# A two-layer mixer and mixture-of-experts trunk: the first sixteen weight units come as converted copies by SyncE's queue, more experts are converted, ScalarE stores the last row tiles

## The chip, the cores and the metric

The kernel runs on one Trainium2 chip, on 8 cores, each with 2048 tokens and 128 more ahead of them (17 row tiles of 128). Every core runs the same program on its own tokens and does not talk to the others. The metric is the device time of the slowest core, in microseconds (us); lower is better.

## The reference, cut to what matters

```
for l in range(2):
    mix = hybrid_mixer(x, ...)                  # in-projection, gating, conv, out-projection
    x = layer_norm(alpha * x + mix)
    ffn = grouped_moe(x, ...)                   # 16 experts, each token goes to 2 of them
    x = layer_norm(alpha * x + ffn)

# grouped_moe, for the two experts e of a token and their gates:
h = silu(t @ w_gate[e]) * (t @ w_up[e])         # 1024 -> 512
out += gate * (h @ w_down[e])                   # 512 -> 1024
```

All inputs and the output are float32. The matmuls of the experts run in bf16.

## The kernel before, in words

A layer has two stages. The **mixer stage** goes over nine blocks (one row tile, then eight of two; `step` and, for the last block, `last_step`, in each engine's program). It ends with the routing: VectorE works out, for each token, its two slots among 16 x 384 (`route_pick`, `route_slots`), GpSimd writes token number and gate to these slots in the DRAM tensor `gd` with indirect DMAs (`scatter_slots`, L1764), and `counts` writes a flag that says whether an expert has more than 384 tokens. Each engine then reads the flag (`value_load`), and jumps over a long fallback that is not run here. ScalarE loads `gd` into `gseg` (L1015), TensorE transposes it, VectorE copies it to `tcol` and `gcol` (L1039).

The **expert stage** goes over 16 experts. For each, GpSimd gathers 3 tiles of 128 rows of `x1b` (the layer's input in bf16) by `tcol` with indirect DMAs (`gather`, L1775), TensorE transposes them (`row_trans`, L608), and multiplies (`expert_up`, `expert_down`, L368). The results are added to the rows of `x1d` by indirect DMAs (`scatter_add`, L1787). On GpSimd the gathers of expert x + 2 come ahead of the scatter-adds of expert x, and those ahead of the loads that `take_unit` issues for x.

The weights of an expert are three **units** (gate, up, down) of 128 x 4096. In SBUF a unit is 1 MB in bf16, and there are 16 slots for units; unit u goes to slot u % 16. Units 0 to 15 (experts 0 to 4 and the gate unit of expert 5) go to slots that the mixer still uses for other things until its last block, each with its own time (`slot_free`): slots 1 and 0 first, then 3, 6 to 9 and 2, then 4 and 5 when the last out-projection is done, and 10 to 15 when all is stored. Later units wait until the expert that used the slot is done (`unit_free`). A unit comes in one of two ways:

- **direct**: GpSimd issues a DMA that reads 2 MB of float32 from the input and writes 1 MB of bf16 into the slot (`load_unit`, L1672). These DMAs go through GpSimd's queue (q0 in the profile), the one that all indirect DMAs use.
- **converted**: during the mixer stage GpSimd issues a DMA from the float32 input to a bf16 copy in DRAM, `wst` (`convert`, L1705). Later SyncE copies 1 MB from `wst` into the slot (`staged`, L1971) through its own queue (q1). Each such copy waits until the copy six before it has landed, and all of them wait for the layer's conversions (`S.wc`).

`STAGED` names the eight experts (in the order in which they are done) whose 24 units are converted: 4, 5, 7, 8, 10, 11, 13, 14. GpSimd issues one conversion at each of three places of a step; 24 of them in layer 0's steps, in layer 1 (whose first block is short and issues none) 21 there and 3 in the last step. The units 0 to 11 are direct: ten of them are issued within GpSimd's `last_step` by `take_slot`, among its small operations and the `scatter_slots` of the last two groups of tiles, and units 10 and 11 behind the gathers of experts 0 and 1. In the expert stage the units of experts 6, 9, 12 and 15 are direct. In layer 0 the six units of the next layer's projection weights follow on the same queue.

SyncE also loads the row tiles and stores each finished one to `x1d` in float32 (L1946) and, after ScalarE's `xb_cast`, to `x1b` in bf16 (L1952). After the flag it copies units 12 to 15 and loads parameters.

```
                take_slot(l, 2)
                take_slot(l, 8)
                take_slot(l, 9)
                ln1_rstd(l, b, 0)
                ln1_rstd(l, b, 1)
                scatter_slots(l, GROUPS[-2])
                take_slot(l, 4)
                take_slot(l, 5)
                scatter_slots(l, GROUPS[-1])
```

Of the kernel before, what the change touches and what calls it, by code (L numbers as in the profile page):

```python
# [17 lines left out]
NE = 16  # L18
# [19 lines left out]
STAGED = (4, 5, 7, 8, 10, 11, 13, 14)  # L38
# [44 lines left out]
def tile_no(b, j):  # L83
    return BLK[b][0] + j
# [27 lines left out]
def build_program():  # L112
# [4 lines left out]
    wst = [[nc.dram_tensor("wst%d_%d" % (l, u), [128, 4096], BF16).ap() for u in range(3 * len(STAGED))] for l in LAYERS]  # L117
# [24 lines left out]
    with ExitStack() as es:  # L142
# [151 lines left out]
        STN = {u: n for n, u in enumerate(u for u in range(3 * NE) if u // 3 in STAGED)}  # L294
# [9 lines left out]
        for key, slot in USES.items():  # L304
            if key[0] != "u" or key[2] not in STN:
                per[slot] += 16
                UN_N[key] = per[slot]

        def un(key):
            if key not in UN_N:  # L310
                n = STN[key[2]] + len(STN) * key[1]
                return S.us[n % NUS], 16 * (n // NUS + 1)
            return S.un[USES[key]], UN_N[key]
# [461 lines left out]
        def act_program(e):  # L775
# [129 lines left out]

            def last_step(l):
                b = NBLK - 1
                tanh_g(l, b, 0)
                tanh_g(l, b, 1)
                gn_tanh(l, b - 1)  # L910
                tanh_g(l, b, 2)
                tanh_g(l, b, 3)
                xb_cast(l, b - 2, 1)
                r_copy(l, b - 2, 1, 3)
                square(l, b, 0)
                gelu_v(l, b, 0)
                gelu_v(l, b, 1)
                xb_cast(l, b - 1, 0)
# [7 lines left out]
                xb_cast(l, b - 1, 1)  # L926
                r_copy(l, b - 1, 1, 2)
                r_copy(l, b, 0, 2)
                xb_cast(l, b, 0)
                r_copy(l, b, 1, 0)  # L930
                xb_cast(l, b, 1)
                r_exp(l, GROUPS[-1])
# [718 lines left out]
        def pool_program(e):  # L1651
# [51 lines left out]
            def convert(l, k):  # L1703
                u = [u for u in STN if STN[u] == k][0]
                e.dma_start(out=wst[l][k].rearrange("p (a b) -> p a b", a=2),  # L1705
                            in_=usrc(l, u).rearrange("p (a b) -> p a b", a=2)).then_inc(S.wc, 16)

# [83 lines left out]
            def step(l, b):  # L1791
                p1 = b >= 1 and full(l, b - 1)
                p2j1 = b >= 2 and full(l, b - 2) and BLK[b - 2][1] == 2
                if p1:
                    gn_affine(l, b - 1)
                if p2j1:
                    ln1_rstd(l, b - 2, 1)
                for cc in range(4):
                    gate_affine(l, b, cc)
                head_copy(l, b)  # L1800
                if not full(l, b):
                    for j in tiles(b + 1):
# [8 lines left out]
                convert(l, 3 * (b - l) + 1)  # L1811
                if p1:
                    ln1_rstd(l, b - 1, 0)
                gate_mix(l, b)
                convert(l, 3 * (b - l) + 2)
                for g in GRP[l]:
                    if g[-1] == b - 3:
                        scatter_slots(l, g)

            def take_slot(l, s_):  # L1820
                slot_free(w, l, s_)
                load_unit(l, s_)

            def last_step(l):
# [13 lines left out]
                take_slot(l, 3)  # L1838
                ln1_rstd(l, b - 1, 1)
                gn_affine(l, b)  # L1840
                take_slot(l, 6)
                take_slot(l, 7)
                gate_mix(l, b)
                take_slot(l, 2)
                take_slot(l, 8)
                take_slot(l, 9)
# [3 lines left out]
                take_slot(l, 4)  # L1850
                take_slot(l, 5)
# [14 lines left out]
            def take_unit(l, u):  # L1866
                if u < 3 * NE:
                    if u // 3 not in STAGED:
# [21 lines left out]
            for l in LAYERS:  # L1890
# [17 lines left out]
                load_unit(l, 10)  # L1908
                load_unit(l, 11)
# [16 lines left out]
        def sp_program(e):  # L1926
# [40 lines left out]
            def staged(l, u):  # L1967
# [3 lines left out]
                e.dma_start(out=units[u % NU], in_=wst[l][STN[u]]).then_inc(s_, 16)  # L1971
# [41 lines left out]
            for l in LAYERS:  # L2013
# [10 lines left out]
                for b in range(NBLK):  # L2024
# [23 lines left out]
                for u in STN:  # L2048
# [84 lines left out]
```

## Time and profile before

| | |
|---|---|
| time, median of 3 runs | 1869.04 us (1865.19 to 1872.45) |
| the profiled execution's own time | 1891.51 us |
| its span (slowest core, core 2) | 1889.9 us |
| spans of the cores | 1860.6 to 1889.9 us |
| busy PE / DVE / ACT / POOL | 69% / 43% / 28% / 32% |
| chain that ended last | PE 43%, DMA 25%, DVE 12%, issue 8%, POOL 5% |
| in the chain: gathers, scatters to gd | 17%, 4% |
| GpSimd's queue (q0) | 164.11 MB, 55.6% of 16 DMA engines' time |
| SyncE's queue (q1) | 112.98 MB, 20.2% |
| conversions, direct loads (with projections), copies from wst | 48, 60, 48 |

PE is TensorE, PEld its weight loads, DVE VectorE, ACT ScalarE, POOL GpSimd, SP SyncE. The times of the rows are us from the start of the span. A DMA's size is counted on the side that it writes. The mixer stages lie at about 40 to 520 and 970 to 1424 us, the expert stages at 578 to 945 and 1485 to 1812 us.

### The profile page before, as it was taken

The page shows a single profiled execution, that of the slowest core. Times are in us where ns is not written, and L with a number is a line of the kernel's source. Part 1 is how long each engine was busy: PE and PEld are TensorE (multiplying, and loading weights), DVE is VectorE, ACT ScalarE, POOL GpSimd, SP SyncE. Part 2 cuts the span into 40 slices and gives each one's busy share as a digit, 9 for nine tenths or more (in the row PEclk, how much of TensorE's full clock was granted, in tenths as well). Part 3 has the DMA queues.
Part 4 walks back from the last instruction along what each step waited for, and adds up shares of the span by engine and source line. Part 5 has one row for each costly group of instructions (what it writes and reads, how often), then busy time and mean ns, then how long its engine had stood idle before and what let it go on. Part 6 is the DMA issues. An engine that isn't in the chain of part 4 may idle for free.

```text
span 1889.9 us, 28270 instructions; the slowest of 8 cores (1860.6 to 1889.9 us)
## 1 busy us (share of the span) xinstructions
PE 1301.1 (69%) x9554; PEld 927.6 (49%) x9554; DVE 816.3 (43%) x1870; ACT 524.1 (28%) x799; POOL 611.8 (32%) x722
## 2 busy tenths in 40 slices
PE   2888988998406576694829999799750576568840
PEld 2666766775304353463417677577630344345520
DVE  3636555455512121233265666666552122122228
ACT  0334333332002121231213333333310122123225
POOL 4222324223414342352223322423332333344321
PEclk8899998998657887897859999999965797798975
DMA  7996544846598988999745566585999899898666
GB/s 152 150 140 136 129 107 93 126 90 147 105 143 168 223 193 185 220 169 184 130 115 79 123 124 123 85 123 101 134 189 95 185 221 200 197 218 169 125 146 265
DMA packets 63807, 283.76 MB, mean 150 GB/s; under 512 B 16998, under 2 KB 17318, under 8 KB 48272
## 3 DMA queue, kind: packets, MB, share of 16 engines
q0 software_dynamic: 34560, 164.11, 55.6%
q1 hardware_dynamic: 27664, 112.98, 20.2%
q10 hardware_dynamic: 1408, 4.39, 0.7%
q8 instruction: 103, 1.69, 0.4%
q14 instruction: 72, 0.59, 0.1%
HBM read 334.58 MB, written 135.17 MB: 249 GB/s over the span
## 4 chain that ended last, share of the span: by engine, by line
PE 43%; DMA 25%; DVE 12%; issue 8%; POOL 5%; ACT 3%; another core or an unknown queue 2%; DVEq 1%; POOLq 0%; SPq 0%; ACTq 0%
PE ps L368 40%; DMA arena<-x1b,tcol 17%; DVE arena L1028 4%; DMA gd<-gab,idxs 4%; ACT arena L779 2%; DMA x1d<-arena,tcol 2%; PE ps L608 2%; DVE rsc L1036 1%; DVE arena L1036 1%; POOL arena L1775 1%; PE ps L499 1%; DMA lnp<-b_spatial 1%; ACT L779 1%; POOL gd L1764 1%
## 5 line engine op out<-in xcount | busy, mean ns | idle before, releaser
L368 PE MATMUL ps<-arena 128*128 128x256 bf16 (+4 forms) x7284 | 1087.7, 310 | 117.7 <-DVE arena L1028 46.2
L368 PEld LDWEIGHTS ps<-arena 128*128 128x128 bf16 x7284 | 715.5, 101 | 447.2 <-issue 176.7
L779 ACT ACTIVATE arena<-ps 128x384 f32<-128x384 f32 (+2 forms) x242 | 150.0, 625 | 581.7 <-PE ps L368 245.5
L1787 POOL DMA_INDIRECT x1d<-arena,tcol x96 | 152.2, 1586 | 414.0 <-ACT arena L779 349.9
L1036 DVE TENSOR_TENSOR arena<-arena,ps 128x384 bf16<-128x384 f32 x128 | 70.7, 554 | 260.7 <-PE ps L368 219.4
L608 PE MATMUL ps<-identb,arena 128*128 128x128 bf16 x768 | 65.4, 251 | 166.6 <-DMA arena<-x1b,tcol 166.2
L779 ACT ACTIVATE arena<-arena 128x1024 bf16<-128x1024 f32 (+2 forms) x115 | 119.5, 1047 | 184.8 <-DVE arena L1028 137.9
L1039 DVE COPY arena<-ps 128x1024 bf16<-128x1024 bf16 (+1 forms) x115 | 79.1, 688 | 199.1 <-PE ps L608 186.0
L779 ACT ACTIVATE arena<-ps,pcol 128x256 bf16<-128x256 f32 (+4 forms) x208 | 86.1, 461 | 276.5 <-PE ps L368 223.0
L608 PEld LDWEIGHTS ps<-identb,arena 128*128 128x128 bf16 x768 | 56.4, 113 | 176.1 <-issue 174.3
L1775 POOL DMA_INDIRECT arena<-x1b,tcol x96 | 100.1, 1042 | 117.1 <-DVE gcol L1039 88.6
L779 ACT ACTIVATE arena<-ps,gcol 128x512 f32<-128x512 f32 x128 | 85.8, 686 | 123.6 <-PE ps L368 85.5
L1028 DVE SCALAR_TENSOR_TENSOR arena<-ps,pcol,arena 128x256 bf16<-128x256 f32 (+4 forms) x140 | 59.8, 465 | 117.5 <-POOL arena L1661 60.6
L1668 POOL TENSOR_TENSOR l1r<-l1mv,mhalf 128x1 f32<-128x1 f32 x33 | 30.2, 915 | 237.1 <-DVE l1mv L1032 230.8
L779 ACT ACT_TABLE_LOAD x40 | 51.3, 1283 | 187.5 <-PE ps L608 148.1
L368 PE MATMUL ps<-wr,arena 128*128 128x16 f32 x528 | 74.7, 285 | 31.5 <-DVE arena L1039 31.1
L368 PEld LDWEIGHTS ps<-wr,arena 128*128 128x128 f32 x528 | 73.8, 224 | 35.7 <-issue 35.5
L1032 DVE TENSOR_SCALAR arena<-ps,gcol 128x512 f32<-128x512 f32 x64 | 47.7, 750 | 84.7 <-PE ps L368 72.2
L597 PE MATMUL ps<-ident,gseg 48*128 48x48 f32 x2 | 0.7, 325 | 117.0 <-DMA gseg<-gd 117.0
L1764 POOL DMA_INDIRECT gd<-gab,idxs x66 | 66.7, 1011 | 26.2 <-issue 18.8
L1028 DVE SCALAR_TENSOR_TENSOR arena<-arena,ps 128x1024 f32<-128x1024 f32 x33 | 40.3, 1220 | 73.5 <-PE ps L368 73.5
L1756 POOL TENSOR_TENSOR arena<-arena 128x256 bf16<-128x256 f32 (+1 forms) x68 | 43.2, 654 | 85.4 <-DVE arena L1028 83.7
(133 smaller groups left out, 1063.6 us busy)
## 6 DMA issues: line engine op xcount, KB each, us to landing
arena<-wst SPq DMA_DIRECT2D x48, 1024.0 KB, 16.4
x1d<-arena SPq DMA_DIRECT2D x33, 512.0 KB, 3.3
wst<-w_gate POOLq DMA_DIRECT2D x16, 1024.0 KB
wst<-w_up POOLq DMA_DIRECT2D x16, 1024.0 KB
wst<-w_down POOLq DMA_DIRECT2D x16, 1024.0 KB
arena<-w_up POOLq DMA_DIRECT2D x16, 1024.0 KB, 25.3
arena<-w_gate POOLq DMA_DIRECT2D x16, 1024.0 KB, 13.8
arena<-w_down POOLq DMA_DIRECT2D x16, 1024.0 KB, 35.6
```

Of the source, the lines that this page charges most:

```text
L368: return e.matmul(out, lhsT, rhs, start=start, stop=stop)
L608: ins = e.transpose(pt[:, q, :], xit[slot][:, q * 128:(q + 1) * 128], identb[:, :])
L779: return e.activation(out=out, in_=in_, func=func, **kw)
L1028: return e.scalar_tensor_tensor(out=out, in0=in0, scalar=scalar, in1=in1, op0=op0, op1=op1)
L1032: return e.tensor_scalar(out=out, in0=in0, scalar1=s1, scalar2=None, op0=op0)
L1036: return e.tensor_tensor(out=out, in0=in0, in1=in1, op=op)
L1039: return e.tensor_copy(out=out, in_=in_)
L1668: return e.tensor_tensor(out=out, in0=in_, in1=mhalf[:, 0:k], op=ALU.pow)
L1756: e.tensor_tensor(out=yT[b % 2][:, h, 0:n], in0=stt_t[h % 2][:, 0:n], in1=guT[:, h, 0:n], op=ALU.mult).then_inc(S.xm, 1)
L1764: e.indirect_dma_start(out=gd[l], out_offset=bass.IndirectOffsetOnAxis(ap=idxs_a[l][:, icol(b) + j, h:h + 1], axis=0), in_=gab_a[l][:, 2 * ...
L1775: e.indirect_dma_start(out=xit[slot], out_offset=None, in_=x1b, in_offset=bass.IndirectOffsetOnAxis(ap=tcol[:, q:q + 1], axis=0), bounds_c ...
L1787: e.indirect_dma_start(out=x1d, out_offset=bass.IndirectOffsetOnAxis(ap=tcol[:, q:q + 1], axis=0), in_=yot[slot], in_offset=None, bounds_c ...
```

## The change

What it does:

- All of units 0 to 15 are now converted units. In layer 0 the experts that stay direct are 6, 9, 12, 15, as before (12 experts, 36 units, are converted, 12 more than before). In layer 1 they are 6, 8, 10, 12, 14 (11 experts, 33 units, are converted, 9 more than before).
- GpSimd issues the conversions at the same three places of a step, now one or two at a time (`convert_some`), and all of them before the last step. Its `last_step` has no loads left, and its expert stage no longer begins with units 10 and 11.
- SyncE leaves its own last step out. It waits for the conversions, then copies units 1, 0, 3, 6, 7, 8, 9, 2, 4, 5 (`HEAD`) as their slots come free, ahead of the flag. After the flag it waits until all stores have landed (`mixed`), and copies units 10 to 15, where it copied 12 to 15.
- The stores of the last five row tiles move to ScalarE's `last_step` (`xb_out`): for each the store to `x1d`, the cast, a wait for the cast, the store to `x1b`.

The diff, cut:

```diff
-STAGED = (4, 5, 7, 8, 10, 11, 13, 14)
+DIRECT = ((6, 9, 12, 15), (6, 8, 10, 12, 14))
...
-        STN = {u: n for n, u in enumerate(u for u in range(3 * NE) if u // 3 in STAGED)}
+        STN = [num(u for u in range(3 * NE) if u // 3 not in DIRECT[l]) for l in LAYERS]
+        HEAD = (1, 0, 3, 6, 7, 8, 9, 2, 4, 5)
+        ST_ORDER = [(l, u) for l in LAYERS for u in HEAD + tuple(u for u in range(10, 3 * NE) if u in STN[l])]
+        ST_N = {key: n for n, key in enumerate(ST_ORDER)}
...
+            def xb_out(l, b, j):
+                i = tile_no(b, j)
+                slot, val = xb_at(l, b, j)
+                w.wait_ge(S.n1, N_T[l, b, j])
+                e.dma_start(out=x1d[i * 128:(i + 1) * 128, :], in_=xt_[i % NXT]).then_inc(S.xs[i % NXT], 16)
+                xb_cast(l, b, j)
+                w.wait_ge(S.xb, N_T[l, b, j])
+                e.dma_start(out=x1b[i * 128:(i + 1) * 128, :], in_=xbt[slot]).then_inc(S.xbs[slot], 16)
...
-                xb_cast(l, b - 2, 1)
+                xb_out(l, b - 2, 1)
...
+            def convert_some(l, b, part):
+
+                k = 3 * (b - l) + part
+                for n in range(len(STN[l]) * k // (24 - 3 * l), len(STN[l]) * (k + 1) // (24 - 3 * l)):
+                    convert(l, n)
...
-                convert(l, 3 * (b - l))
+                convert_some(l, b, 0)
...
-                if l > 0:
-                    for k in range(21, 24):
-                        convert(l, k)
-                take_slot(l, 1)
-                take_slot(l, 0)
...
-                take_slot(l, 4)
-                take_slot(l, 5)
...
-                load_unit(l, 10)
-                load_unit(l, 11)
...
-                for b in range(NBLK):
+                for b in range(NBLK - 1):
                     step(l, b)
...
-                b = NBLK - 1
-                for (b2, j) in ((b - 1, 1), (b, 0), (b, 1)):
-                    x1_store(l, b2, j)
-                    xb_store(l, b2, j)
+                w.wait_ge(S.wc, 16 * sum(len(STN[q]) for q in range(l + 1)))
+                for u in HEAD:
+                    slot_free(w, l, u)
+                    staged(l, u)
                 w.wait_ge(S.flag, l + 1)
...
-                w.wait_ge(S.wc, 16 * len(STN) * (l + 1))
-                for u in range(12, 16):
-                    staged(l, u)
+                mixed(w, l)
+                for u in range(10, NU):
+                    if u in STN[l]:
+                        staged(l, u)
```

How it moves instructions, at two places. First GpSimd in the last step of layer 0, from the last-but-one rstd to the flag (L1668 and L1680 are a reciprocal square root, L1756 and L1774 `gate_mix`, L1672 a direct load, L1764 and L1782 a scatter to gd). Before:

```order
L1668 TENSOR_TENSOR vr<-vr,mhalf 128x4 x2
L1672 DMA arena<-w_gate 128x4096
L1668 TENSOR_TENSOR l1r<-l1mv,mhalf 128x1
L1661 TENSOR_SCALAR arena<-arena,pcol 128x256 x4
L1672 DMA arena<-w_gate 128x4096
L1672 DMA arena<-w_up 128x4096
L1756 TENSOR_TENSOR arena<-arena 128x256 x4
L1672 DMA arena<-w_down 128x4096 x2
L1672 DMA arena<-w_gate 128x4096
L1668 TENSOR_TENSOR l1r<-l1mv,mhalf 128x1 x2
L1764 DMA gd<-gab,idxs 6144x2 x16
L1672 DMA arena<-w_up 128x4096
```

and two more rows: a second load (unit 5), then the last eight scatters. Now:

```order
L1680 TENSOR_TENSOR vr<-vr,mhalf 128x4 x2
L1680 TENSOR_TENSOR l1r<-l1mv,mhalf 128x1
L1673 TENSOR_SCALAR arena<-arena,pcol 128x256 x4
L1774 TENSOR_TENSOR arena<-arena 128x256 x4
L1680 TENSOR_TENSOR l1r<-l1mv,mhalf 128x1 x2
L1782 DMA gd<-gab,idxs 6144x2 x24
L1900 TENSOR_LOAD flag
```

All loads are gone from this stretch, and the 24 scatters stand together. Second SyncE at the end of layer 0's mixer. Before it had five pairs of stores ahead of the flag (the last two shown; L1946 and L1952):

```order
L1946 DMA x1d<-arena 128x1024
L1952 DMA x1b<-arena 128x1024
L1946 DMA x1d<-arena 128x1024
L1952 DMA x1b<-arena 128x1024
L2036 TENSOR_LOAD flag
```

Now ten copies stand there, after the last store that it keeps (the numbers are those of the converted copies in `wst`):

```order
L1951 DMA x1b<-arena 128x1024
L1970 DMA arena<-wst_1 128x4096
L1970 DMA arena<-wst_0 128x4096
L1970 DMA arena<-wst_3 128x4096
L1970 DMA arena<-wst_6 128x4096
L1970 DMA arena<-wst_7 128x4096
L1970 DMA arena<-wst_8 128x4096
L1970 DMA arena<-wst_9 128x4096
L1970 DMA arena<-wst_2 128x4096
L1970 DMA arena<-wst_4 128x4096
L1970 DMA arena<-wst_5 128x4096
L2035 TENSOR_LOAD flag
```

The five pairs are on ScalarE now, around its casts.

## Rows read from the trace of the kernel before

**Rows 1.** Chain that ended last, in order of time: start, us, what
```profile
531.26 31.70 DMA gd<-gab,idxs
563.03 9.34 DMA gseg<-gd
...
1433.17 40.45 DMA gd<-gab,idxs
1473.68 5.48 DMA gseg<-gd
```

**Rows 2.** Timeline of POOL, end of layer 0's mixer: start, us, engine, line, operation
```profile
407.05 0.58 POOL L1705 DMA_DIRECT2D wst<-w_down  x1
...
518.37 0.60 POOL L1672 DMA_DIRECT2D arena<-w_down  x1
...
531.26 0.97 POOL L1764 DMA_INDIRECT gd<-gab,idxs  x1 [0.30 <-issue]
574.08 1.07 POOL L1775 DMA_INDIRECT arena<-x1b,tcol  x1 [41.85 <-DVE gcol L1039]
```

**Rows 3.** Timeline of DVE, the flag and the first work behind it, both layers
```profile
521.73 0.15 DVE L1032 TENSOR_SCALAR flag<-flagf 128x1 int32<-128x1 f32 x1
537.48 0.91 DVE L1632 MEMSET arena<- 128x1024 bf16 x1 [15.60 <-issue]
...
1423.66 0.15 DVE L1032 TENSOR_SCALAR flag<-flagf 128x1 int32<-128x1 f32 x1
1446.16 0.91 DVE L1632 MEMSET arena<- 128x1024 bf16 x1 [22.36 <-issue]
```

**Rows 4.** Timeline of PE, where it waits for gathered rows
```profile
577.97 2.87 PE L608 MATMUL ps<-identb,arena 128*128 128x128 bf16 x24 [5.01 <-DMA arena<-x1b,tcol]
666.80 1.01 PE L608 MATMUL ps<-identb,arena 128*128 128x128 bf16 x8 [18.83 <-DMA arena<-x1b,tcol]
...
1484.55 1.01 PE L608 MATMUL ps<-identb,arena 128*128 128x128 bf16 x8 [4.81 <-DMA arena<-x1b,tcol]
```

**Rows 5.** Windows: us, busy PE, PEld, DVE, ACT, POOL, then PEclk, DMA share, GB/s
```profile
534.00:560.00 26.00, 0.00 (x0) 0.00 (x0) 5.47 (x6) 0.00 (x0) 0.00 (x0) 0.50 1.01 154
560.00:580.00 20.00, 2.48 (x21) 2.15 (x22) 1.01 (x3) 0.00 (x0) 4.70 (x5) 0.50 0.52 145
600.00:800.00 200.00, 136.22 (x921) 85.75 (x919) 42.47 (x68) 46.19 (x75) 73.57 (x62) 0.85 0.94 206
1484.00:1760.00 276.00, 197.05 (x1399) 131.08 (x1400) 63.92 (x102) 71.41 (x114) 109.27 (x93) 0.85 0.94 198
```

**Rows 6.** By line, issue to landing: L1775 (gathers), then L1971 (copies from wst)
```profile
DMA to landing us min/median/max: 3.5/21.3/54.4
...
DMA to landing us min/median/max: 10.4/16.4/33.8
```

**Rows 7.** DMA queue, stretch 240 to 300 (three conversions): packets, MB, share
```profile
q0 software_dynamic: 148, 3.15, 31.5%
```

**Rows 8.** DMA queues, stretch 460 to 480 (direct loads), then 760 to 820 (copies)
```profile
q0 software_dynamic: 455, 3.33, 89.5%
...
q1 hardware_dynamic: 864, 6.29, 33.2%
```

**Rows 9.** Timelines of SP, ACT and DVE on core 4, layer 1
```profile
1443.43 6.50 SPq L1971 DMA_DIRECT2D arena<-wst  x4
...
1450.75 0.37 ACTq L1015 DMA_DIRECT2D gseg<-gd  x1
...
1466.70 0.21 DVE L1039 CAST tcol<-ps 128x48 int32<-128x48 f32 x1 [16.37 <-PE ps L598]
```

**Rows 10.** Line L1952 (store to x1b by SP): duration of the issue, ns
```profile
L1952 SPq DMA_DIRECT2D x1b<-arena x33: 319/320/4814, 113.6 to 1404.2; - x33
```

**Rows 11.** Timeline of ACT, its last routing step; then the waits of 90 to 115
```profile
506.95 1.28 ACT L779 ACT_TABLE_LOAD   x1 [4.85 <-DVE rsc L1036]
...
DVE arena L1028 <- DMA lnp<-ln_b: 8.9, 1, 8.9
```

More of the change, by code:

```diff
@@ L116, in build_program @@
     gd = [nc.dram_tensor("gd%d" % l, [NSLOT, 2], F32).ap() for l in LAYERS]
-    wst = [[nc.dram_tensor("wst%d_%d" % (l, u), [128, 4096], BF16).ap() for u in range(3 * len(STAGED))] for l in LAYERS]
+    wst = [[nc.dram_tensor("wst%d_%d" % (l, u), [128, 4096], BF16).ap() for u in range(3 * (NE - len(DIRECT[l])))] for l in LAYERS]
     def din(name, shape):
@@ L304, in build_program @@
         for key, slot in USES.items():
-            if key[0] != "u" or key[2] not in STN:
+            if key[0] != "u" or key[2] not in STN[key[1]]:
                 per[slot] += 16
@@ L310, in un @@
             if key not in UN_N:
-                n = STN[key[2]] + len(STN) * key[1]
+                n = ST_N[key[1], key[2]]
                 return S.us[n % NUS], 16 * (n // NUS + 1)
@@ L917, in last_step @@
                 gelu_v(l, b, 1)
-                xb_cast(l, b - 1, 0)
+                xb_out(l, b - 1, 0)
                 square(l, b, 1)
@@ L925, in last_step @@
                 gn_tanh(l, b)
-                xb_cast(l, b - 1, 1)
+                xb_out(l, b - 1, 1)
                 r_copy(l, b - 1, 1, 2)
                 r_copy(l, b, 0, 2)
-                xb_cast(l, b, 0)
+                xb_out(l, b, 0)
                 r_copy(l, b, 1, 0)
-                xb_cast(l, b, 1)
+                xb_out(l, b, 1)
                 r_exp(l, GROUPS[-1])
@@ L1703, in convert @@
             def convert(l, k):
-                u = [u for u in STN if STN[u] == k][0]
+                u = [u for u in STN[l] if STN[l][u] == k + 1][0]
                 e.dma_start(out=wst[l][k].rearrange("p (a b) -> p a b", a=2),
                             in_=usrc(l, u).rearrange("p (a b) -> p a b", a=2)).then_inc(S.wc, 16)
+            def convert_some(l, b, part):
+                k = 3 * (b - l) + part
+                for n in range(len(STN[l]) * k // (24 - 3 * l), len(STN[l]) * (k + 1) // (24 - 3 * l)):
+                    convert(l, n)
             def gate_affine(l, b, cc):
@@ L1810, in step @@
                         ln2_rstd(b + 1, j)
-                convert(l, 3 * (b - l) + 1)
+                convert_some(l, b, 1)
                 if p1:
@@ L1814, in step @@
                 gate_mix(l, b)
-                convert(l, 3 * (b - l) + 2)
+                convert_some(l, b, 2)
                 for g in GRP[l]:
@@ L1818, in step @@
                         scatter_slots(l, g)
-            def take_slot(l, s_):
-                slot_free(w, l, s_)
-                load_unit(l, s_)
             def last_step(l):
@@ L1837, in last_step @@
                 v_rstd(l, b, 1)
-                take_slot(l, 3)
                 ln1_rstd(l, b - 1, 1)
                 gn_affine(l, b)
-                take_slot(l, 6)
-                take_slot(l, 7)
                 gate_mix(l, b)
-                take_slot(l, 2)
-                take_slot(l, 8)
-                take_slot(l, 9)
                 ln1_rstd(l, b, 0)
@@ L1867, in take_unit @@
                 if u < 3 * NE:
-                    if u // 3 not in STAGED:
+                    if u // 3 in DIRECT[l]:
                         unit_free(w, l, u - NU)
@@ L1970, in staged @@
                     w.wait_ge(s_, n - 16)
-                e.dma_start(out=units[u % NU], in_=wst[l][STN[u]]).then_inc(s_, 16)
+                e.dma_start(out=units[u % NU], in_=wst[l][STN[l][u] - 1]).then_inc(s_, 16)
             def fallback(l):
@@ L2047, in sp_program @@
                     ln_load(l2b_bc, l2b_d[1], S.lnl2)
-                for u in STN:
+                for u in STN[l]:
                     if u >= NU:
```

## The prediction, made before the change was run

> **What bounds the kernel now.** I read the chain of waits first. Between the mixer and the expert stage of each layer it runs through two DMAs, the last scatter to gd and the load of gseg [rows 1]: the scatter issued at 531.3 lands 31.7 us later, in layer 1 40.4 us later. The timeline of POOL says why [rows 2]: the direct loads of units 4 and 5 were issued up to 518.4, just ahead of the last eight scatters on the same queue, and these are done in order. Meanwhile TensorE does nothing. From the flag (521.9) to the first row transposes (578.0) it is 56.1 us, in layer 1 from 1423.8 to 1484.6, 60.7 us [rows 3, 4].
>
> Then I read the windows by stage [rows 5]. In the expert stages the 16 DMA engines are 94% busy and TensorE only 68% to 71%; it waits for gathered rows, up to 18.8 us at a time, where the gathers stand behind a pair of direct loads (there are four such pairs in either layer; [rows 4] has the first wait of layer 0). So two things can shorten the kernel: an earlier start of the expert stage, and less DMA work in it.
>
> Prices of a unit in time of all 16 engines: a conversion 31.5% of 60 us for three, 6.3 us [rows 7]; a direct load 89.5% of 20 us for 3.33 MB, 5.4 us a MB and 5.6 us for 1.05 MB; a copy from wst 33.2% of 60 us for 6.29 MB, 3.3 us a unit [rows 8].
>
> **The change part by part.**
>
> *The scatters without loads ahead (a gain).* With no load on GpSimd's queue the last scatter should land as fast as the fastest indirect DMA here, 3.5 us [rows 6]. That takes 28.2 us from layer 0 and 36.9 from layer 1 [rows 1].
>
> *What is late next: the jump past the fallback.* VectorE goes on 15.6 us after the flag in layer 0 and 22.4 in layer 1 [rows 3], that is at 537.5 and 1446.2, while the scatter would have landed at 534.8 and 1436.7. The instructions behind the jump have to be fetched by the same DMA engines, which direct loads kept full then; without these I take 0 lost in layer 0 (ends 0 and 3) and 3 in layer 1 (ends 0 and 9.5).
>
> *The gseg load and the first gathers beside six copies (a cost).* Before, gseg came after four copies were through and took 9.3 and 5.5 us [rows 1]. Now SyncE issues units 10 to 15 at about the same moment. The nearest row is core 4, where gseg was issued right behind four copies: 15.9 us until tcol was written [rows 9]. I take it: 6.6 us lost in layer 0, 10.4 in layer 1; the ends are 0 and twice as much. The first gathers took 3.9 us (574.1 to 578.0) [rows 2, 4]; six copies of 1.05 MB at 206 GB/s [rows 5] take some 31 us, so the gathers meet the second half of them. I take 4 us a layer, with ends of 0 and of the stage's median of 21.3 us [rows 6], 17 more. The Trainium skill (DMA: Bandwidth & Descriptors, Queues, rings and completion order) says that each DMA engine goes round-robin between queues packet by packet; by that the 48 KB of gseg would wait for a few packets only, and both terms would be near 0. Core 4's row speaks against it; what it would give is rival C below.
>
> *Units 10 and 11.* Two direct loads, 11.2 us of engine time, leave the queue ahead of expert 2's gathers; two copies, 6.6 us, come on the other queue. In a stage with 94% busy engines that is worth up to 4.6 us a layer; I take 3, as part of it falls where the engines were half idle (52%, [rows 5]). The ends are 0 and 4.6.
>
> *Layer 1's fifth direct expert (a cost).* Three units come direct instead of copied, 3 x 2.3 = 6.9 us more work of the engines in a full stage, and there are five pairs of loads ahead of gathers instead of four. I take 8; the ends are 0, if it falls into the 6% of the engines' time that is free, and 18.8, one more wait as in [rows 4].
>
> *21 more conversions in the mixer stages.* They are 36 x 6.3 = 227 us on the queue of layer 0 with some 380 us for it, 33 x 6.3 = 208 in 350 us of layer 1. On GpSimd a further conversion costs its 0.6 us of issue [rows 2], 12 us over the steps of layer 0, on an engine that is busy 32% of the span. I take 0. The other end is the one wait of the mixer that ends with a DMA, 8.9 us for the norm's weights [rows 11]: doubled, 9 us. SyncE's first copy waits for all conversions; these were issued up to 407 [rows 2], and with some five of 6.3 us still queued they are in DRAM by 440. The ten early copies (33 us of engines) must only be in by expert 0, which is over 110 us later, so a late conversion queue costs nothing until it is some 60 us late.
>
> *Ten stores by ScalarE in each last step.* An issue is 0.32 us [rows 10]; five pairs with the wait for the cast between them are some 4 us a layer, in a step where ScalarE is mostly idle, and its last function there, the routing's exponential, waits 4.85 us for VectorE [rows 11]. I take 0. The other end is a mechanism of its own (rival D).
>
> Sum: layer 0 gives 28.2 - 0 - 6.6 - 4 + 3 = 20.6; layer 1 gives 36.9 - 3 - 10.4 - 4 + 3 - 8 = 14.5. Together 35 us. The profiled execution took 1891.5 us, 1.2% over the median of the runs, 1869.0; the sum is against 1891.5, and scaled by 0.988 it is 35 us less than the median as well: **1834 us**.
>
> **The rivals.**
>
> *A: only work that vanishes counts.* The engines are full from 534 to 560 (share 1.01) and then for the whole stage [rows 5]; an earlier gather merely stands in a longer line, and the stage ends when its DMA work is done. Then the gain is the work that leaves the time behind 518: four direct loads (4, 5, 10, 11), 22.4 us, against two copies, 6.6, is 15.8 a layer, less 6.9 in layer 1: 24.7 us, scaled 24, so 1845 us. For it speaks the 94%; against it the 20 us from 560 on with a share of 0.52, which can be filled. The Trainium skill (same page, Issuing engines are not separate DMA queues) says as much: another issuing engine saves only issue time, since all run on the same 16 engines.
>
> *B: the copies crowd out the short transfers.* SyncE's copies took up to 33.8 us to land [rows 6], and six are in flight now. If gseg has to wait for most of them (some 25 us over 9.3 in layer 0, 28 over 5.5 in layer 1) and the gathers take 6 more, the early scatter is eaten: 28.2 - 25 - 6 + 3 = 0 and 36.9 - 28 - 6 + 3 - 8 = -2. Then nothing changes: 1870 us. Against it: core 4 needed 15.9 [rows 9].
>
> *C: more than forecast.* The short transfers pass between the copies (25 us more, the two terms at 0), and the jump costs nothing (3): 35 + 28 = 63, scaled 62, so 1807 us. For it: gseg took 9.3 us beside parameter loads.
>
> *D: slower, by ScalarE's issues.* The issue of a store to x1b took 4.8 us at worst [rows 10], when the engines were full. ScalarE now issues 20 such DMAs, some of them next to the ten early copies, and everything behind them on ScalarE (squares, roots, copies for the router) is on the way to the flag. It decides once an issue takes over 1.8 us (35 / 20) beyond the slack; at 3.2 us each it is 64 us lost against 35 gained: 1869 + 29 = 1898 us. Against it: the median is 0.32 us, and direct loads were in flight in the last step before as well.
>
> **How the numbers follow.** Chances: the forecast 0.45, A 0.2, B 0.1, C 0.2, D 0.05. No change means within 0.5% (9.3 us), about what a measurement of this kernel can tell. The forecast, A and C are faster, B is no change, D is slower: 0.85, 0.1 and 0.05. All bounds at once would reach from 1796 (C with 4.6 for units 10 and 11 and no cost of the fifth expert, 11 us more) to over 1900; 8 in 10 is from **1802 to 1860**, from just beyond C to past A, halfway to B.
>
> **What the changed profile would show.** The scatter to gd lands within 5 us of its last issue, or that step is wrong. From the flag to the first row transposes it takes 38 us in layer 0 (56.1 - 17.6) and 41 in layer 1 (60.7 - 19.5); near 56 and 60 is B, near 31 in both is C. The span from first transposes to the end of the stage stays, within 5 us, what it was in layer 0 (A: it grows by 5 or more) and grows by some 5 in layer 1, with five long waits of TensorE for rows. ScalarE's stores have issues of 0.3 us, and the mixer stages keep their length; if they are longer by over 5 us each, the conversions or the stores (D) cost what I put at 0. A chain of waits that runs through a copy from wst into expert 0 or 1 would mean that the early copies are late, which I exclude.

## The result, and the profile after

The changed kernel is slower: 1965.46 us (median of 4 runs) against 1870.74 us of the kernel before beside it, a ratio of 1.046 (95% interval 1.039 to 1.053). That is not the quotient of the two medians (1.051): the ratios, here and below, leave out executions in which the cores of one die had a lower granted clock and took longer (here one of 1993.77 us, of e5 one of 1929 us). I had forecast 1834 us. Its slowest core is core 1, from which the rows below are.

I split every core's span at marks of its trace and took medians over the eight cores. A **mixer** ends at the write of the flag (layer 1's begins at the first norm of its row tiles), a **gap** runs from there to the first row transposes, and a **stage** to TensorE's last matmul in it. In us:

| | mixer 0 | gap 0 | stage 0 | mixer 1 | gap 1 | stage 1 |
|---|---|---|---|---|---|---|
| before | 528.7 | 49.2 | 362.7 | 463.5 | 57.5 | 322.3 |
| after | 591.3 | 40.5 | 357.9 | 502.1 | 42.8 | 335.0 |
| difference | +62.6 | -8.7 | -4.8 | +38.6 | -14.7 | +12.7 |

They add up to +86 us, and 4.6% of 1870.7 is 86; as the profiled execution of the kernel before was a long one (1891.5 us), part of that agreement is chance. The gaps became shorter, as forecast, and the two mixer stages, which I had left unchanged, are 101 us longer.

The chain of waits of after (start, us, what) answers to [rows 1]:

```profile
135.86 56.20 another core or an unknown queue
...
252.09 48.38 DMA arena<-x
...
604.24 13.96 DMA gd<-gab,idxs
618.27 7.51 DMA gseg<-gd
...
1522.25 16.12 DMA gd<-gab,idxs
1538.44 6.85 DMA gseg<-gd
```

The last scatters land after 14.0 and 16.1 us instead of 31.7 and 40.4 on core 2 before: that part works, though not down to the 5 us that I had named. VectorE's jump is no hindrance either (timeline of DVE, core 1; it answers to [rows 3]):

```profile
595.09 0.15 DVE L1044 TENSOR_SCALAR flag<-flagf 128x1 int32<-128x1 f32 x1
603.53 0.91 DVE L1644 MEMSET arena<- 128x1024 bf16 x1 [8.30 <-issue]
```

And the first row transposes come 39.3 us after the flag ([rows 4] of before, on core 2: 56.1), at

```profile
634.56 1.01 PE L611 MATMUL ps<-identb,arena 128*128 128x128 bf16 x8 [8.20 <-DMA arena<-x1b,tcol]
```

 But in the chain two pieces of some 50 us are new, and both lie in layer 0's mixer. The waits of 100 to 600 (engine, tile, line, what it waited for: us, times, longest) give one of them its name:

```profile
ACT arena L782 <- DMA arena<-x: 105.3, 4, 56.3
```

Before, the same entry was 4.1 us. L782 is the line of ScalarE's helper (L779 before), and the operation that waits is the first one on a fresh row tile: the mixer waits for its input. The line of the row tiles' loads (L1940 after, then L1941 before), who waited for it and how long its DMAs took:

```profile
who waited for it (us, times):
  ACT arena L782: 105.3, 4
  DVE l2st L1235: 54.2, 3
...
DMA to landing us min/median/max: 3.7/21.5/83.6
```

```profile
who waited for it (us, times):
  ACT arena L779: 4.1, 1
...
DMA to landing us min/median/max: 3.6/6.4/61.7
```

A row tile of 512 KB took 21.5 us in the median, where it had taken 6.4. The DMA queues of 120 to 180 of after (packets, MB, share of the 16 engines) show against what it stood:

```profile
q0 software_dynamic: 295, 6.46, 97.3%
q1 hardware_dynamic: 290, 0.87, 4.6%
```

q0 carries only conversions here, q1 the row tiles. Both moved the same number of packets, 295 and 290: one from each in turn. A packet of q0 held 22 KB on average, one of q1 3 KB. (The packets include small ones, of 4 bytes; of q0 197 were of 32 KB and held an engine for 4.7 us each in the mean.) So while q0 always has a packet waiting, q1 moves 1 byte for 7 of q0's. The Trainium skill (DMA: Bandwidth & Descriptors, Queues, rings and completion order) says that each engine goes round-robin between its queues packet by packet; these two counts agree. In the kernel before the same stretch reads

```profile
q0 software_dynamic: 206, 4.65, 57.8%
q1 hardware_dynamic: 1326, 4.03, 21.5%
```

While q0 pauses, q1 moves freely: 1326 packets, not 290. The windows (us; busy PE, PEld, DVE, ACT, POOL; PEclk, DMA share, GB/s) of after and then of before show what it means for the engines:

```profile
100.00:200.00 100.00, 50.09 (x409) 38.85 (x407) 23.13 (x56) 19.79 (x30) 16.46 (x27) 0.76 0.94 126
200.00:300.00 100.00, 87.55 (x673) 66.34 (x671) 53.99 (x164) 30.81 (x44) 26.76 (x40) 0.93 0.92 118
```

```profile
100.00:200.00 100.00, 88.61 (x701) 68.44 (x699) 50.70 (x149) 35.82 (x55) 25.62 (x40) 0.95 0.78 130
200.00:300.00 100.00, 89.25 (x701) 67.39 (x700) 55.42 (x162) 36.04 (x53) 28.99 (x42) 0.97 0.52 117
```

From 100 to 200 TensorE did 409 matmuls instead of 701. The DMA share says 0.94 instead of 0.78 while the GB/s hardly differ (126, 130): the engines are held for longer, not used for more. After those waits the granted clock was 0.76 in this stretch, where it was 0.95.

### The profile page after: what moved, and what is told of

The parts are those of the page before. It is cut to its first block, busy times and chain, and to the rows that moved or that the text cites. A ratio compares the mean times of both kernels' runs of the same rounds, so it can differ in the third digit from the quotient of the medians.

```text
span 1967.0 us, 28324 instructions; the slowest of 8 cores (1940.8 to 1967.0 us)
## 1 busy us (share of the span) xinstructions
PE 1332.1 (68%) x9554; PEld 941.6 (48%) x9554; DVE 816.1 (41%) x1870; ACT 522.9 (27%) x799; POOL 612.5 (31%) x722
## 4 chain that ended last, share of the span: by engine, by line
PE 37%; DMA 26%; DVE 11%; issue 8%; another core or an unknown queue 7%; POOL 5%; ACT 4%; DVEq 1%; SPq 0%; POOLq 0%; ACTq 0%
PE ps L371 33%; DMA arena<-x1b,tcol 15%; DVE arena L1040 4%; ACT arena L782 3%; DMA arena<-x 2%; DMA lnp<-ln_b 2%; DMA x1d<-arena,tcol 2%; PE ps L611 2%; DMA gd<-gab,idxs 2%; DVE rsc L1048 1%; DMA lnp<-b_spatial 1%; ACT L782 1%; PE ps L502 1%; DVE arena L1048 1%
## 5 line engine op out<-in xcount | busy, mean ns | idle before, releaser
L371 PE MATMUL ps<-arena 128*128 128x256 bf16 (+4 forms) x7284 | 1110.8, 314 | 112.8 <-DVE arena L1040 40.6
L782 ACT ACTIVATE arena<-ps 128x384 f32<-128x384 f32 (+2 forms) x242 | 150.1, 625 | 570.6 <-PE ps L371 237.0
L782 ACT ACTIVATE arena<-arena 128x1024 bf16<-128x1024 f32 (+2 forms) x115 | 119.8, 1048 | 323.3 <-DVE arena L1040 179.8
L611 PE MATMUL ps<-identb,arena 128*128 128x128 bf16 x768 | 67.9, 257 | 149.0 <-DMA arena<-x1b,tcol 148.1
L782 ACT ACTIVATE arena<-ps,pcol 128x256 bf16<-128x256 f32 (+4 forms) x208 | 85.8, 461 | 256.1 <-PE ps L371 198.7
L611 PEld LDWEIGHTS ps<-identb,arena 128*128 128x128 bf16 x768 | 59.3, 116 | 158.2 <-issue 156.8
L782 ACT ACTIVATE arena<-ps,gcol 128x512 f32<-128x512 f32 x128 | 85.7, 686 | 120.7 <-PE ps L371 89.9
L395 PE MATMUL ps<-identb,arena 128*128 128x128 bf16 x272 | 23.9, 256 | 122.1 <-ACT arena L782 122.1
L1680 POOL TENSOR_TENSOR l1r<-l1mv,mhalf 128x1 f32<-128x1 f32 x33 | 30.4, 922 | 238.5 <-DVE l1mv L1044 232.2
L1774 POOL TENSOR_TENSOR arena<-arena 128x256 bf16<-128x256 f32 (+1 forms) x68 | 43.2, 654 | 143.9 <-ACT arena L782 86.1
L1044 DVE TENSOR_SCALAR arena<-ps,gcol 128x512 f32<-128x512 f32 x64 | 47.6, 750 | 81.2 <-PE ps L371 68.3
L395 PEld LDWEIGHTS ps<-identb,arena 128*128 128x128 bf16 x272 | 20.6, 116 | 124.0 <-issue 123.9
L1782 POOL DMA_INDIRECT gd<-gab,idxs x66 | 66.6, 1009 | 36.3 <-DVE gab L1048 19.2
## 6 DMA issues: line engine op xcount, KB each, us to landing
arena<-x1d SPq DMA_DIRECT2D x25, 512.0 KB, 10.9
```

Source lines behind the costliest of these rows:

```text
L371: return e.matmul(out, lhsT, rhs, start=start, stop=stop)
L395: ins = e.transpose(pt[:, q, :], xct[j][:, q * 128:(q + 1) * 128], identb[:, :])
L611: ins = e.transpose(pt[:, q, :], xit[slot][:, q * 128:(q + 1) * 128], identb[:, :])
L782: return e.activation(out=out, in_=in_, func=func, **kw)
L1044: return e.tensor_scalar(out=out, in0=in0, scalar1=s1, scalar2=None, op0=op0)
L1774: e.tensor_tensor(out=yT[b % 2][:, h, 0:n], in0=stt_t[h % 2][:, 0:n], in1=guT[:, h, 0:n], op=ALU.mult).then_inc(S.xm, 1)
```

## The experiments

All ratios are against the kernel before on the same chip: 1871 us beside after, 1882 beside e1 to e4, 1870 beside e7 and e8, 1864 beside e9 to e11. So the times of different groups compare by their ratios only. They are from three timed rounds (e1 to e4) or five (e7 to e11); e5 and e6 have none. Theory **T**: the number of conversions makes the mixers longer, since their queue no longer runs empty. In the form in which I put it down before e1, it says more: the row tiles starve because their small packets take turns with the conversions' large ones. The rivals are named with each run. This is the table they rest on (same marks; conversions per layer):

| | conversions | mixer 0 | gap 0 | stage 0 | mixer 1 | gap 1 | stage 1 | us | ratio |
|---|---|---|---|---|---|---|---|---|---|
| before | 24, 24 | 528.7 | 49.2 | 362.7 | 463.5 | 57.5 | 322.3 | | 1 |
| after | 36, 33 | 591.3 | 40.5 | 357.9 | 502.1 | 42.8 | 335.0 | 1965 | 1.046 |
| e1 | 36, 33 | 590.8 | 47.6 | 357.5 | 501.9 | 51.4 | 324.6 | 1983 | 1.054 |
| e2 | 36, 33 | 567.1 | 42.6 | 360.0 | 497.9 | 42.7 | 326.7 | 1945 | 1.037 |
| e3 | 24, 24 | 522.8 | 42.1 | 383.2 | 463.3 | 44.7 | 347.4 | 1907 | 1.015 |
| e4 | 36, 33 | 590.1 | 39.6 | 357.9 | 501.8 | 43.0 | 326.6 | 1968 | 1.048 |
| e7 | 24, 24 | 523.8 | 44.9 | 355.4 | 462.0 | 49.5 | 321.2 | 1866 | 0.997 |
| e8 | 28, 28 | 532.9 | 40.8 | 354.5 | 468.3 | 41.3 | 320.0 | 1860 | 0.994 |
| e9 | 32, 32 | 547.7 | 47.2 | 356.8 | 490.3 | 50.3 | 319.1 | 1919 | 1.028 |
| e10 | 30, 30 | 545.5 | 42.3 | 360.9 | 476.7 | 42.7 | 327.4 | 1893 | 1.015 |
| e11 | 26, 26 | 526.8 | 38.6 | 353.6 | 463.5 | 39.0 | 322.0 | 1846 | 0.991 |

The row "before" is of the profiled execution of 1891.5 us, some 20 us above the median. It reads high: e7, whose mixers do the same work and whose stages nearly so, has 5 us less in mixer 0 and 7 in stage 0. Sums of differences to that row come out 8 to 25 us more favourable than the ratios (after's alone does not); where two experiments are compared with each other this falls away. e3, e7, e8, e10 and e11 lie within 2% of the kernel before, on the side that their intervals say.

**e1, the kernel before with the conversions of after.** The additional 12 and 9 go to a tensor that nobody reads; everything else is as before, but that all conversions of layer 1 are issued within its steps (before, three came in the last step).

```diff
                 for n in range(total * k // (24 - 3 * l), total * (k + 1) // (24 - 3 * l)):
                     extra = min(n // 3, 12 if l == 0 else 9)
+                    if n % 3 == 2 and n < (36, 27)[l]:
+                        e.dma_start(out=wsx[l][extra]..., in_=usrc(l, extra)...).then_inc(S.wc, 16)
```

> The kernel before with nothing changed but 36 and 33 conversions instead of 24 and 24 (12 and 9 go to copies that nobody reads). Theory T (a conversion's 32 KB packets alternate one for one with the 4 KB packets of SyncE's row tiles on each DMA engine; once GpSimd's queue has no pause, the row tiles starve): the flag of layer 0 comes about 60 us later than before (589 instead of 529, median of the cores), layer 1's mixer takes about 38 us more (502 instead of 464), the whole is about 1965 us. Rival R1 (the early copies on SyncE's queue, its wait for the conversions, or ScalarE's stores hold the mixer up): the mixers keep their 529 and 464 us, the whole stays within 10 us of 1870.

Measured 1982.56 us, ratio 1.054 (1.050 to 1.058). Mixers of 590.8 and 501.9 against 591.3 and 502.1 in after: the conversions alone give the whole loss of the mixers, and R1 is refuted. Its queues from 120 to 180 moved equal numbers of packets again:

```profile
q0 software_dynamic: 276, 6.10, 92.9%
q1 hardware_dynamic: 276, 0.94, 5.4%
```

**e2, after with conversions in small packets.** The rows of `wst` are laid 4160 elements apart, so that no two rows in DRAM are adjacent.

```diff
-    ... nc.dram_tensor("wst%d_%d" % (l, u), [128, 4096], BF16).ap() ...
+    ... nc.dram_tensor("wst%d_%d" % (l, u), [128, 4160], BF16).ap()[:, 0:4096] ...
```

> The changed kernel with each row of the bf16 copies padded by 64 elements, so that a conversion is cut into packets of 8 KB instead of 32 KB; bytes read and written are the same. Theory T: a row tile's packet then waits for one of 8 KB (0.7 us instead of 3 to 5), the mixers come back to within 10 us of 529 and 464 us, and the whole is about 1965 - 62 - 38 = 1865 us or less. Rival R2 (the engines or the DRAM have no time left for 21 more conversions, whatever the size of a packet): the mixers stay over 570 and 490 us and the whole stays over 1940.

Measured 1945.48 us, 1.037 (1.029 to 1.045). The queues from 120 to 180:

```profile
q0 software_dynamic: 794, 5.75, 84.1%
q1 hardware_dynamic: 798, 2.38, 15.3%
```

The turns stay one to one (794, 798), the row tiles get 2.38 MB instead of 0.87, and layer 0's mixer gets 24 of its 63 us back, layer 1's 4 of 39. My expectation of 1865 missed, and what came is close to the rival R2, that the engines or the DRAM have no time left (over 570, 490 and 1940 us; measured 567, 498 and 1945). Packet size is a part of the cause, not the cause: a conversion took 84.1% of 60 us for 5.75 MB, 9.2 us a unit, so 36 of them still fill 331 us. The row tiles' median rose even, from 21.5 to 37.3 us, while the longest fell from 83.6 to 55.8 us: the median is not what the mixer's length follows.

**e3, after with 24 conversions.** Experts 6, 7, 9, 10, 12 to 15 are direct.

```diff
-DIRECT = ((6, 9, 12, 15), (6, 8, 10, 12, 14))
+DIRECT = ((6, 7, 9, 10, 12, 13, 14, 15), (6, 7, 9, 10, 12, 13, 14, 15))
```

> The changed kernel with experts 6, 7, 9, 10, 12, 13, 14, 15 direct in both layers, so that 24 units a layer are converted, as before; units 0 to 15 still come as copies. Theory T and R2: the mixers are back at 529 and 464 us within 5; the gap from the flag to the first gathered rows stays at 41 and 43 us (before 49 and 57.5); the expert stages pay for 12 and 9 more direct units, 2.3 us of the engines each, 28 and 21 us over 358 and 335. The whole is then about 1965 - 100 + 49 = 1910 us. Rival R1: the mixers stay long.

Measured 1907.10 us, 1.015 (1.011 to 1.019), as expected. Both mixers are back (522.8, 463.3) and the gaps stay short. The stages pay, 20.5 and 25.1 us more than before, since four more experts come by loads in a stretch whose engines were 94% busy [rows 5] and are now always busy:

```profile
620.00:780.00 160.00, 100.10 (x723) 67.79 (x721) 34.12 (x54) 36.72 (x60) 64.00 (x57) 0.83 1.00 189
```

**e4, after with the five pairs of stores back on SyncE**, put between the early copies in the order in which tiles and slots come free; ScalarE does the cast alone.

```diff
-                xb_out(l, b - 2, 1)
+                xb_cast(l, b - 2, 1)
...
+                    x1_store(l, b2, j)
+                    xb_store(l, b2, j)
```

> The changed kernel with the stores of the last five row tiles back on SyncE, between the early copies, and ScalarE's last step as before. If ScalarE's stores cost what my rival D feared, the whole falls by over 10 us; theory T says that it stays within 5 us of the changed kernel, 1960 to 1970.

Measured 1968.05 us, 1.048 (1.043 to 1.052), the same as after (1.046): ScalarE's stores cost nothing that shows. In after the issues of its stores to `x1d` took 326 to 347 ns, those to `x1b` 326 in the median and 3191 at worst:

```profile
L913 ACTq DMA_DIRECT2D x1d<-arena x10: 326/326/347, 490.8 to 1487.6; - x10
```

**e5 and e6, the additional conversions on some cores only.** The kernel before; the 12 and 9 conversions stand in a branch on an input that is 0 on cores 0 and 4. Nobody reads them or waits for them.

```diff
+                    which = e.value_load(hm[0:1, 0:1].bitcast(I32))
+                    with e.If(which > 0):
+                        e.memset(mhx[:, :], 0.0)
+                    with e.Else():
+                        e.dma_start(out=wsx[l][n]..., in_=usrc(l, n)...).then_inc(S.wx, 16)
```

That is e5, in which cores 0 and 4 convert more; in e6 the two branches are exchanged (the other six cores).

> The kernel before with its 24 conversions, and 12 and 9 more, that nobody reads, on cores 0 and 4 alone. If what starves the row tiles is inside a core (its 16 DMA engines, one packet of each queue in turn), cores 0 and 4 have their flag of layer 0 about 60 us later than before (589) and a mixer of about 500 us in layer 1, and the six others stay at 529 and 464. If it is the DRAM that all cores load together, the two gain most of it back, since six cores load it no more than before: under 20 and 15 us longer.

> The same extras on cores 1, 2, 3, 5, 6, 7 and none on 0 and 4. Inside a core: 0 and 4 stay within 5 us of 529 and 464, the six have 589 and 500. DRAM: cores 0 and 4 are longer too, by over 10 us.

The profiled executions took 1863.3 us (e5) and 1941.9 us (e6). End of layer 0's mixer and length of layer 1's, in us. "Neighbour" is the other core of the pair 0-1, 2-3, 4-5, 6-7:

| this core / neighbour | cores | mixer 0 | mixer 1 |
|---|---|---|---|
| without / without | e5: 2, 3, 6, 7 | 525 to 528 | 460 to 464 |
| without / with | e5: 1, 5; e6: 0, 4 | 523 to 526 | 461 to 466 |
| with / without | e5: 0, 4; e6: 1, 5 | 552 to 560 | 460 to 463 |
| with / with | e6: 2, 3, 6, 7 | 575 to 586 | 463 to 494 |

The same 36 conversions cost a core some 30 us in layer 0 and nothing in layer 1 if its neighbour runs 24, and some 55 and up to 31 if the neighbour runs 36 as well. Neither expectation came out whole: inside a core alone, all cores with more conversions would have shown 589 and 500; by a DRAM that all eight load together, cores 0 and 4 of e6 would have been longer. The queue of cores 1 and 2 of e6, from 120 to 420:

```profile
q0 software_dynamic: 1616, 28.32, 70.7%
```

```profile
q0 software_dynamic: 1534, 26.68, 78.4%
```

Core 1 (neighbour without) paid 7.9 us of the 16 engines' time for a conversion (212 us for 27.0 units of 1.05 MB), core 2 (neighbour with) 9.2 (235 for 25.4), and got fewer done. The others agree: 7.4 to 7.9 on the four cores of e5 and e6 whose neighbour was without, 9.1 to 9.3 on the four whose neighbour was with. So there are two causes: turns within a core, and something that the two cores of a pair share, which makes each conversion longer. What that is (the memory, or the way to it) these runs don't tell.

**e7, the kernel before with the last scatters ahead of the loads of units 4 and 5.** This is the first term of my sum alone.

```diff
                 scatter_slots(l, GROUPS[-2])
+                scatter_slots(l, GROUPS[-1])
                 take_slot(l, 4)
                 take_slot(l, 5)
-                scatter_slots(l, GROUPS[-1])
```

> The kernel before with one thing moved: units 4 and 5 are loaded behind the last eight scatters instead of ahead of them. No conversion is added. The part of my prediction on the scatters says that gseg is issued some 20 us after the flag instead of 35 (layer 0) and 43 (layer 1), so that the gap from flag to rows shrinks by 9 and 15 us as in the changed kernel, less some 5 for the two loads ahead of the first gathers: 10 to 20 us faster than before in all, ratio 0.990 to 0.995. Rival: the DMA work is the same, the expert stages take the gap back, ratio 1.00.

Measured 1865.82 us, 0.997 (0.995 to 1.000). The gaps became 4.3 and 8.0 us shorter, the time 5 us, where I had expected 10 to 20. Neither is near the 28.2 and 36.9 of my first term: with no load ahead of them on the queue the last scatters still took 15.0 and 21.5 us, and gseg 10.2 and 11.9:

```profile
534.64 15.01 DMA gd<-gab,idxs
549.72 10.18 DMA gseg<-gd
1413.36 21.46 DMA gd<-gab,idxs
1434.89 11.86 DMA gseg<-gd
```

What runs beside them is SyncE's copies behind the flag: GpSimd issues the last scatter some 9 us after the flag, and SyncE starts these copies at about that time. Two cores of e3 show the difference (timeline of SP, chain of the core). Core 4, where the copies start ahead of the last scatter, then core 7, where they start behind it:

```profile
522.29 7.45 SPq L1970 DMA_DIRECT2D arena<-wst  x6
525.76 23.98 DMA gd<-gab,idxs
```

```profile
540.23 9.62 DMA gd<-gab,idxs
540.26 7.68 SPq L1970 DMA_DIRECT2D arena<-wst  x6
```

In layer 1 it is 21.6 against 6.5 us, and the gaps of the two cores are 51.0 and 49.1 against 36.3 and 35.9. Over all cores and both layers of after, e2, e3, e4, e7, e8, e10 and e11, gseg is issued 4.6 to 12.1 us (median 7.3) after the last scatter in the 13 gaps where the first copy comes at least 1.5 us after that scatter, and 8.4 to 24.1 us (median 14.9) in the 98 where it comes ahead of it. So the scatters are slow beside the copies. No run held the copies back on purpose, so the gain from doing that is not measured.

**e8, e11, e9: the kernel before with 28, 26 and 32 conversions.** e8 converts units 4, 5, 10 and 11, e11 units 4 and 5, e9 units 2, 4, 5, 7 to 11. SyncE copies those below 10 after its stores, ahead of the flag, and waits for all stores before 10 to 15 (in e11 12 to 15). The stores stay on SyncE, and all conversions are issued within the steps. e11:

```diff
-        STN = {... for u in range(3 * NE) if u // 3 in STAGED)}
+        STN = {... for u in range(3 * NE) if u // 3 in STAGED or u in (4, 5))}
...
                 scatter_slots(l, GROUPS[-2])
-                take_slot(l, 4)
-                take_slot(l, 5)
                 scatter_slots(l, GROUPS[-1])
...
+                w.wait_ge(S.wc, 16 * len(STN) * (l + 1))
+                for u in (4, 5):
+                    slot_free(w, l, u)
+                    staged(l, u)
                 w.wait_ge(S.flag, l + 1)
```

> The kernel before, but units 4, 5, 10 and 11 are converted and copied by SyncE too (28 conversions a layer instead of 24), the other eight early units stay direct. Theory T: 28 conversions of some 9.5 us under load are 266 us of some 380, the queue still has pauses, the mixers stay within 8 us of 529 and 464; the gap shrinks by 9 and 15 us and the expert stages by up to 5 each. 15 to 30 us faster than before, ratio 0.984 to 0.992. If the mixers already grow by over 15 us each, the knee lies below 28.

> The kernel before with units 4 and 5 alone converted and copied by SyncE, 26 conversions a layer; units 10 and 11 direct behind the first gathers, as before. T (the gain of the kernel with four more copies is the scatters without loads ahead): gaps near 41, mixers within 3 us of before, 1858 to 1866 us, the same as with four. R (units 10 and 11 carry a part of it, as I predicted with 3 us a layer): expert stages of 362 and 322 instead of 354 and 320, 4 to 8 us slower than with four, 1864 to 1870 us.

> Thirty-two conversions a layer: the kernel before with units 2, 4, 5, 7, 8, 9, 10 and 11 converted and copied by SyncE. T (the queue of conversions has a limit; 28 cost each mixer 4 to 5 us, 36 cost layer 0 63 us and 33 cost layer 1 39 us): it lies between, layer 0's mixer near 550 to 565 and layer 1's near 485 to 495, gaps 41, about 1885 to 1915 us, slower than before. R (what after loses comes from its other parts, the head of ten copies ahead of the flag or the stores on ScalarE, more than from the number of conversions): mixers within 10 us of before, gaps 41, under 1865 us.

e8: 1859.96 us, 0.994 (0.992 to 0.997), a little faster than the kernel before, by less than the 15 to 30 us that I had expected. e11: 1845.52 us, **0.991 (0.987 to 0.994)**, the lowest ratio of all, though its interval touches e8's. e9: 1918.76 us, 1.028 (1.025 to 1.032). In e11 (core 2) the row tiles' loads and the mixer's queues from 120 to 180 are as they were before, and the scatters have no load ahead of them:

```profile
DMA to landing us min/median/max: 3.5/7.0/58.3
```

```profile
q0 software_dynamic: 191, 4.16, 50.8%
q1 hardware_dynamic: 1341, 4.07, 23.5%
```

```profile
528.23 17.59 DMA gd<-gab,idxs
545.89 7.56 DMA gseg<-gd
```

q0 leaves half of the time free, and q1 moved 1341 packets then, not 191. e11's gaps are 6.3 and 10.5 us shorter than e7's, where the two units still came direct, behind the scatters: it takes both, the loads off this queue and the scatters alone (layer 1's last three conversions also left its last step, which was not tried by itself). e9's mixers (547.7, 490.3) are just below and in the middle of what T expected, its time just above (1885 to 1915), and R, that after's losses come from the rest of the change, is refuted: e9 has neither the stores on ScalarE nor the ten early copies. Its gaps, 47.2 and 50.3, missed both expectations of 41: VectorE goes on 14.2 us after the flag in the median, where it is 7.5 in e11, and six copies are issued just ahead of the flag. That these are the cause was not tried. e11 against e8: units 10 and 11 as copies gained nothing (stages 353.6 and 322.0 against 354.5 and 320.0), and two conversions less gave 6.1 and 4.8 us in the mixers. e11 came out below both expectations, of which T's on mixers and gaps held.

**e10, after with 30 conversions** (`DIRECT = ((6, 8, 10, 12, 14, 15), (6, 8, 10, 12, 14, 15))`).

> The changed kernel with six direct experts in either layer (6, 8, 10, 12, 14, 15), so 30 conversions a layer. T: the mixers lose 10 to 25 us and 5 to 15 us against before instead of 63 and 39, the gaps stay near 41, the expert stages lie between after and the kernel with 24 conversions, some 370 and 337; about 1865 to 1900 us. R (the loss grows in proportion to the conversions beyond 24, 5.2 and 4.3 us each): the mixers at 560 and 489, about 1915 us.

Measured 1893.26 us, 1.015 (1.011 to 1.019), as T expected; only the stages (360.9, 327.4) are some 10 us shorter than the 370 and 337. With e11, e8, e9 and after, layer 0's mixer against before is: -2 us at 26 conversions, +4 at 28, +17 at 30, +19 at 32, +63 at 36. Layer 1's: 0, +5, +13, +27, and +39 at 33. The first two conversions are free; the last four of layer 0 cost 11 us each.

## Why the prediction was wrong, by its own steps

- **21 more conversions in the mixer stages: 0, at most 9 us.** This is the step that failed. It cost 62.6 + 38.6 = 101 us, and e1 shows it alone. I had counted 36 x 6.3 = 227 us on the queue with 380 us for it. The price of 6.3 was of a stretch where the queue had pauses [rows 7]; the stretch of 120 to 180 of the same trace, shown above, gives 7.8. In after it was 97.3% of 60 us for 6.16 units, 9.5 us, on both cores of a pair at once, and 36 x 9.5 = 342 us. And I asked only when the conversions would be done, not who shares the engines with them: the row tiles, of 3 KB packets, which the mixer waits for. My other end, the wait for the norm's weights doubled, was taken from a transfer that had nothing to do with it: the norm's weights took 47.0 us to land in after and 51.4 before. (That 12 more issues of 0.6 us are 7 us and not 12 changes nothing.)
- **The scatters without loads ahead: 28.2 and 36.9 us.** Right in kind, too large, and wrong by the prediction's own sign, a landing within 5 us. On core 2, for which it was worked out, gseg was issued 10.9 and 15.0 us after the last scatter instead of 31.7 and 40.5, which is 20.8 and 25.5 us. The 3.5 us that I had put for the landing was the fastest gather's, at another place; the last scatters run beside SyncE's copies (e7), which is rival B's mechanism at a transfer for which B did not name it. Core 2 also had one of the longest gaps: over the eight cores the median gap fell by 8.7 and 14.7 us, core 2's by 17.4 and 18.7.
- **The jump past the fallback: 0 and 3 us.** VectorE goes on 6.5 and 6.0 us after the flag in the median, before the scatters have landed. Nothing is lost; the 3 of layer 1 was too much.
- **gseg beside six copies: 6.6 and 10.4 us.** Too large. On core 2 it is 7.9 us from gseg's issue to tcol in layer 0, where it was 10.0, and 8.5 where it was 6.2. I had also set core 4's time to tcol against times to landing; like for like its 15.9 is 5.9 and 9.7 more than core 2's. The rule of turns put it near 0, and the trace agrees with that. Core 4's 15.9 us [rows 9], which I preferred, did not come again (9.3 on core 4 in layer 1 now); its reason stays open.
- **The first gathers: 4 us.** From tcol to the row transposes it is 10.6 and 9.2 us on core 2 instead of 4.9 and 4.7: 5.7 and 4.5, about right.
- The sum of these on core 2 is 17.2 and 18.7 us, its gaps are 38.7 and 42.0, and I had forecast 38 and 41. A scatter that was overrated and a gseg load that was feared cancel; a sum that comes out right proves none of its terms.
- **Units 10 and 11: 3 us a layer.** Not seen: e11 and e8 differ by -0.9 and +2.0 in the stages.
- **Layer 1's fifth direct expert: 8 us.** With what units 10 and 11 were to give, the stage should have grown by 5. It grew by 12.7 in after and by 4.4 and 4.3 in e2 and e4, which have the same direct experts: about right, and one profile of a stage is uncertain by several us.
- **Ten stores by ScalarE: 0.** Right (e4). Rival D had the right sign and the wrong mechanism, and of A, B and C none says anything of the mixers.

The text did say that longer mixers would mean the conversions or the stores. But it gave a slower kernel 5 in 100, and by the stores alone.

## What to carry to other kernels

A background transfer has to be priced with the queue as full as the change will make it and with the neighbouring core doing the same, and the question is which small transfers it shares the engines with, not only whether it is done in time. Look at the counts of packets of two queues, not at their shares: equal counts mean that one is held to the other's pace. When a change does one thing too often, try a small part of it first: two of the twelve units moved gave the gain (e11, 0.991) that all twelve buried. And ask what starts beside a short transfer that everything waits for, not only what is ahead of it on its queue: the last scatters had the queue to themselves and were still slow beside another queue's copies.

## What the runs showed of the hardware

- In after a row tile's load slowed from 6.4 to 21.5 us (median) when q0 rose from 58% to 97% of the engines, with the total at 146 and 123 GB/s (shares and rates in the stretches of 120 to 180). With padded rows the turns stayed equal in number (794, 798) at 7 KB a packet.
- Two cores of a pair slow each other's conversions (7.4 to 7.9 us with a neighbour that runs 24, 9.1 to 9.3 with one that runs 36), while a core without additional ones beside a neighbour with them lost nothing in its mixers.
- The last scatters, of 8 bytes a slot, took 14 to 21 us to land on the slowest cores of after and e7, with no load ahead of them on their queue, and 6.5 to 9.6 us on a core of e3 where SyncE's copies began just behind them instead of ahead (24.0 and 21.6 us on another core of it). What the copies hold up (the engines, or the way to DRAM) isn't settled.
